# Expert tokens and outputs kept in slot order in DRAM by indirect transfers, in place of one-hot matmuls, with a reworked second mixer layer

## What was changed

**Experts.** Two DRAM tensors are new, `x_slots` and `y_slots` (2 rounds x 8 experts x 128 slots x 1024). GpSimd writes each token's normed row to the two slots it was given, by four indirect DMAs (two picks x two token tiles), with row numbers that VectorE's `pick_rows` works out. SyncE's `load_slots` loads the next expert's 128 rows into half of `xn`, behind the ninth tile (n = 8) of the expert before, and `turn_slots` transposes them on TensorE, where `gather` stood. The first expert keeps the one-hot gather (`gather_first`). GpSimd stores `ye` of each expert but the last to `y_slots`; ScalarE waits for that store before it writes `ye` again. In the last expert GpSimd gathers each token's two rows from `y_slots` (four indirect DMAs into `xn`), VectorE adds them by gate at half tiles 8 and 24 (`add_picked`), and only the last expert's output goes through `comb`, `combT` and `back_to_tokens`.

**Zeros.** At the start of layer 1, behind its two small clears, GpSimd clears `hT[:, 0:4]` (128x1024), stores it to all 16 blocks of `x_slots`, stores 16 rows of it to `y_slots` and waits for that last store; `rstd_of_norm(2)` comes behind the wait.

**Layer 1.** The output projection is split: 96 fp32r products by `half_tokens`, with heads split to `c1_hi` (ScalarE) and `c1_lo` (VectorE) and four more weight halves split by `hi` and `lo`. The decay uses split `GT` in fp32r and a bf16 mask: six products in place of four. The gate products use a split `wif`. Of the copies of queries and keys VectorE takes the odd heads. SyncE's first six expert tiles wait on other events, since both output tiles are now split too.

**The diff, cut.**

```diff
@@ SyncE, load_expert
-                    if j < RING - LAYER_RING:
+                    if j == 0:
+                        sp.wait_ge(tiles_used, 1)
+                    elif j == 1:
+                        sp.wait_ge(llo_ready, N_OUT1 + 3)
+                    elif j == 2:
+                        sp.wait_ge(llo_ready, HALVES)
+                    elif j < RING:
                         sp.wait_ge(lsplit_used, HALVES)
-                    elif j < RING:
-                        sp.wait_ge(tiles_used, j - LAYER_RING + 1)
...
+                    if n == N_SLOTS and not final:
+                        sp.wait_ge(slots_filled, 16 * 2 * TT)
+                        sp.wait_ge(disp_done, passed(pair, q, 2, 2))
+                        load_slots(r, e + 1, 1 - q)
+            def load_slots(r, e, parity):
+                rows = x_slots[(slice(0, 1) if r is None else bass.ds(r, 1)), bass.ds(e, 1), :, :]
+                sp.dma_start(xn[:, parity, :], rows.rearrange("a b s d -> (a b s) d")).then_inc(xg_in[parity], 16)
@@ GpSimd
             pool.wait_ge(res_added, 8)
             pool.memset(upad1[:, :, 0:PAD1], 0.0).then_inc(pads_ready, 1)
             pool.memset(v_aug[:, :, :, P:P + 1], 1.0).then_inc(pads_ready, 1)
+            zeros = hT[:, 0:4, :].rearrange("p a b -> p (a b)")
+            pool.memset(zeros, 0.0).then_inc(zeros_ready, 1)
+            pool.wait_ge(zeros_ready, 1)
+            for r in range(ROUNDS):
+                for e in range(NE):
+                    pool.dma_start(x_slots[r, e, :, :], zeros).then_inc(slots_zeroed, 16)
+            pool.dma_start(y_slots[0, NE - 1, 0:16, :], zeros[0:16, :]).then_inc(ye_stored, 16)
+            pool.wait_ge(ye_stored, 16)
             rstd_of_norm(2)
...
             rstd_of_norm(3)
+            pool.wait_ge(slots_zeroed, 16 * ROUNDS * NE)
+            pool.wait_ge(xn_ready, 2 * 4)
+            pool.wait_ge(picks_ready, 1)
+            for t in range(TT):
+                for pick in range(2):
+                    n = pick * TT + t
+                    pool.indirect_dma_start(out=x_rows[:, :], out_offset=bass.IndirectOffsetOnAxis(ap=slot_row[:, n:n + 1], axis=0),
+                                            in_=xn[:, t, :], in_offset=None).then_inc(slots_filled, 16)
+            def store_or_sum(r, pair, q, e, final):
+                if not final:
+                    pool.wait_ge(ye_left, passed(pair, q, 1, 1))
+                    pool.wait_ge(ye_right, passed(pair, q, 1, 1))
...
+                    pool.dma_start(rows.rearrange("a b s d -> (a b s) d"), ye[0:CAP, :]).then_inc(ye_stored, 16)
+                    return
...
+                for pick in range(2):
+                    if pick:
+                        pool.wait_ge(picked_added, at_end(r, 2 * TT, TT))
+                    for t in range(TT):
+                        n = pick * TT + t
+                        pool.indirect_dma_start(out=xn[:, t, :], out_offset=None, in_=rows,
+                                                in_offset=bass.IndirectOffsetOnAxis(ap=sum_row[:, n:n + 1], axis=0)
+                                                ).then_inc(picked_in[t], 16)
@@ ScalarE: queries and keys, heads, experts
             for h in range(H):
+                if h % 2:
+                    continue
...
+                if h == 4:
+                    hi(N_OUT1 + 2)
...
+            hi(N_OUT1 + 3)
+            heads_hi(3)
...
+                act.wait_ge(ye_stored, passed(pair, q, 16, 16))
                 act.activation(ye[0:CAP, 0:512], ps[2][0:CAP, :], ACT.Copy).then_inc(ye_left, 1)
@@ VectorE
+            link(dve.tensor_copy(GT_hi[:, :], GT[:, :]))
+            dve.tensor_tensor(GT_lo[:, :], GT[:, :], GT_hi[:, :].bitcast(F32), ALU.subtract).then_inc(gtsplit_ready, 1)
+            lo(N_OUT1)
+            lo(N_OUT1 + 1)
...
+            for h in range(1, H, 2):
+                dve.wait_ge(qk1_ready, h + 1)
+                b = (6, 7, 1, 2)[h % 4]
+                dve.tensor_copy(qT1[:, h, :], ps[b][:, 0:T])
+                dve.tensor_scalar(kT1[:, h, :], ps[b][:, T:2 * T], P ** -0.5, None, ALU.mult).then_inc(qk1_dve, 1)
+                if h == 5:
+                    lo(N_OUT1 + 2)
...
+            lo(N_OUT1 + 3)
+            heads_lo(3)
...
-                    if u in (U_ADD, U_ADD + 2):
-                        add_rows(r, pair, q, 0, u // 2)
                     if not final:
-                        if u == U_ROUTE:
-                            route_columns(pair, q, e + 1)
-                        if u == U_ROUTE + 2:
-                            route_slots(pair, q, 1)
-                        if u == U_ROUTE + 8:
-                            route_gates(pair, q, 1)
...
+                    else:
+                        if u == U_COMB:
+                            last_gates(r)
+                        if u in U_PICK:
+                            add_picked(r, U_PICK.index(u))
...
-                dve.memset(ye[:, :], 0.0).then_inc(ye_left, 1)
-                dve.memset(combT[:, 0:P], 0.0).then_inc(ye_right, 1)
-                dve.memset(combT[:, P:T], 0.0).then_inc(combT_ready, 1)
...
                 for u in range(SPLITS - 1):
                     lo_expert(first, 0, u)
                 for b in range(2):
                     gathered_lo(first, 0, 0, b)
+                if r is None:
+                    pick_rows()
+                round_gates(r)
                 all_experts(dve, r, expert)
@@ TensorE
-                pe.matmul(e[:, 0:T], neg_sel[:, h, :].bitcast(F32), GT[:, :], start=True, stop=False)
-                pe.matmul(e[:, 0:P], ident[:, :], mask_kq[:, :], start=False, stop=True)
...
+                pe.matmul(e[:, 0:T], neg_sel[:, h, :], GT_hi[:, :], start=True, stop=False)
+                pe.matmul(e[:, 0:T], neg_sel[:, h, :], GT_lo[:, :], start=False, stop=False)
+                pe.matmul(e[:, 0:P], ident_b[:, :], mask_kq[:, :], start=False, stop=True)
...
-            out_proj(T_OUT1, catT1, (3, 1, 2, 0))
+            pe.wait_ge(hclo_ready, 4)
+            half_tokens(N_OUT1, (1, 2), c1_split, proj_ready, frees=False)
+            turn_heads(2)
+            half_tokens(N_OUT1 + 1, (3, 0), c1_split, proj_ready)
+            turn_heads(3)
+            pe.wait_ge(hclo_ready, 8)
+            half_tokens(N_OUT1 + 2, (1, 2), c1_split, proj_ready)
+            half_tokens(N_OUT1 + 3, (3, 0), c1_split, proj_ready)
...
+            def turn_slots(pair, q, ahead):
+                parity = (q + ahead) % 2
+                pe.wait_ge(xg_in[parity], (pair + ahead) * 16)
+                for k in range(KD):
+                    last = pe.transpose(ps[5 + k // 4][:, (k % 4) * CAP:(k % 4 + 1) * CAP], xn[:, parity, k * P:(k + 1) * P], ident[:, :])
...
-                    if u in (U_ADD, U_ADD + 2):
-                        back_to_tokens(r, pair, q, 0, u // 2)
...
                     if u == U_GATHER and not final:
-                        gather(pair, q, 1)
+                        turn_slots(pair, q, 1)
```

More of the change, by code:

```diff
@@ L27 @@
 I32 = mybir.dt.int32
+U32 = mybir.dt.uint32
 BF16 = mybir.dt.bfloat16
@@ L107, in bass_hybrid_trunk @@
     halves += [(t, h) for t in range(T_U, T_QK1) for h in range(2)]
+    N_OUT1 = len(halves)
+    halves += [(T_OUT1 + t, h) for h in range(2) for t in range(2)]
     HALVES = len(halves)
@@ L765, in _ @@
                     p = (h - 5) // 2 if h < 9 else 2
[L766 to L769, removed]
+                    heads_hi(p)
+            hi(N_OUT1 + 3)
+            heads_hi(3)
             norm_squares(3)
@@ new lines, in add_picked @@
+            def add_picked(r, pick):
+                if pick:
+                    dve.wait_ge(picked_added, at_end(r, 2 * TT, TT))
+                for t in range(TT):
+                    dve.wait_ge(picked_in[t], at_end(r, 2 * 16, 16 * (pick + 1)))
+                    n = pick * TT + t
+                    dve.scalar_tensor_tensor(out=xres[:, t, :], in0=xn[:, t, :], scalar=picks[:, GATE, n:n + 1],
+                                             in1=xres[:, t, :], op0=ALU.mult, op1=ALU.add).then_inc(picked_added, 1)
@@ L1265, in turn @@
                         if frees and k == 0 and t == 0:
-                            last.then_inc(tiles_used, 1)
+                            last.then_inc(lsplit_used, 1)
                         if t == TT - 1 and k % 2:
@@ L1312, in turn_heads @@
                 if p >= 2:
-                    pe.wait_ge(hcT_act, 2 * (p - 1))
+                    pe.wait_ge(hclo_ready, 2 * (p - 1))
                 for k in (2 * p, 2 * p + 1):
                     for t in range(TT):
-                        last = pe.transpose(ps[(7, 0)[p % 2]][:, (k % 2) * T + t * P:(k % 2) * T + (t + 1) * P],
+                        last = pe.transpose(ps[(7, 0, 7, 4)[p]][:, (k % 2) * T + t * P:(k % 2) * T + (t + 1) * P],
                                             hc[:, t, k * P:(k + 1) * P], ident[:, :])
                 last.then_inc(hcT_ready, 1)
-            def out_proj(t0, src, banks):
```

(32 more changed lines are left out.)

220 lines of the change are left out of this document (153 added, 67 removed).

## The program it belongs to

```python
# layer 1 (odd): mLSTM, per-head norm, output projection
x = x + odd_mixer(rms_norm(x, l1_norm1_g), ...)      # ends in: hc.reshape(b, s, 1024) @ l1_w_out
x = x + moe_swiglu(rms_norm(x, l1_norm2_g), l1_router, l1_e_gate, l1_e_up, l1_e_down)
return rms_norm(x, final_norm_g)

def moe_swiglu(h, router, e_gate, e_up, e_down):
    top_vals, top_idx = lax.top_k(h @ router, 2)
    gates = jax.nn.softmax(top_vals, axis=-1)
    combine = jnp.sum(one_hot(top_idx, 8) * gates[..., None], axis=-2)
    for e in range(8):                               # e_gate, e_up (1024, 3584), e_down (3584, 1024)
        y = y + combine[..., e:e+1] * swiglu(h, e_gate[e], e_up[e], e_down[e])
```

## The kernel as it stood

| | before |
|---|---|
| median of 3 runs, us | 1554.01 (1553.1 to 1562.33) |
| the profiled execution, us | 1552.57 |
| its span, us | 1550.7 |
| TensorE busy, us | 1490.0 (96%), 7476 instructions |
| VectorE busy, us | 1143.8 (74%), 976 |
| ScalarE busy, us | 956.2 (62%), 861 |
| GpSimd busy, us | 49.0 (3%), 73 |
| moved by DMA | 423.57 MB, mean 273 GB/s |

### One profiled run, no edit

How to read it: one execution, slowest core, us unless ns; L and a number is a source line. 1 busy time by engine, 2 the same in 40 slices (tenths; PEclk the granted TensorE clock), 3 DMA queues, 4 the chain that set the end, 5 groups by cost and what they waited for, 6 DMA issues and landing times.

```text
span 1550.7 us, 19045 instructions
## 1 busy us (share of the span) xinstructions
PE 1490.0 (96%) x7476; PEld 1229.3 (79%) x7476; DVE 1143.8 (74%) x976; ACT 956.2 (62%) x861; POOL 49.0 (3%) x73
## 2 busy tenths in 40 slices
PE   6998999998998799999999999999999999999996
PEld 6977899988874588878878878878887887887884
DVE  5864554544632688889789888978988988988885
ACT  4434444335541577767777777777777777777773
POOL 7200000000000000000000000000000000000000
PEclk9998999999999899999999999999999999999998
DMA  9511455553551499999999989989999999998970
GB/s 283 186 55 55 150 177 189 192 190 124 174 218 55 152 348 371 335 337 379 341 330 365 364 325 361 377 324 338 371 337 338 375 344 340 364 360 325 368 283 29
DMA packets 200416, 423.57 MB, mean 273 GB/s; under 512 B 7216, under 2 KB 44296, under 8 KB 200328
## 3 DMA queue, kind: packets, MB, share of 16 engines
q1 hardware_dynamic: 200184, 421.80, 74.9%
q10 hardware_dynamic: 144, 0.52, 0.1%
HBM read 421.26 MB, written 1.05 MB: 272 GB/s over the span
## 4 chain that ended last, share of the span: by engine, by line
PE 90%; ACT 4%; DVE 3%; issue 2%; DMA 0%; POOL 0%; DVEq 0%; POOLq 0%; ACTq 0%; SPq 0%
PE bank L1656 19%; PE bank L1639 12%; PE bank L1643 12%; PE bank L1642 12%; PE bank L1342 7%; PE bank L1343 7%; PE bank L1344 7%; PE bank L1621 2%; PE bank L1334 2%; PE bank L1608 2%; ACT w_hi L784 2%; PE bank L1668 2%; PE bank L1448 1%; ACT l_w L621 1%; DVE l_w L886 1%
## 5 line engine op out<-in xcount | busy, mean ns | idle before, releaser
L1157 DVE TENSOR_TENSOR w_lo<-ring,w_hi 128x2048 fp32r<-128x2048 f32 x336 | 768.1, 2291 | 136.9 <-ACT w_hi L784 136.1
L784 ACT ACTIVATE w_hi<-ring 128x2048 fp32r<-128x2048 f32 x336 | 644.1, 1918 | 172.9 <-PE bank L1639 130.6
L1639 PE MATMUL bank<-w_hi,x_hi 128*128 128x512 f32 x896 | 357.7, 399 | 2.5 <-issue 1.6
L1643 PE MATMUL bank<-w_hi,x_lo 128*128 128x512 f32 x896 | 349.1, 390 | 0.0
L1642 PE MATMUL bank<-w_lo,x_hi 128*128 128x512 f32 x896 | 348.8, 389 | 0.0
L886 DVE TENSOR_TENSOR l_w<-ring,l_w 128x2048 fp32r<-128x2048 f32 x59 | 135.3, 2294 | 122.2 <-ACT l_w L621 122.1
L1639 PEld LDWEIGHTS bank<-w_hi,x_hi 128*128 128x128 f32 x896 | 168.3, 188 | 43.0 <-issue 8.7
L1642 PEld LDWEIGHTS bank<-w_lo,x_hi 128*128 128x128 f32 x896 | 168.3, 188 | 37.5 <-issue 3.8
L1643 PEld LDWEIGHTS bank<-w_hi,x_lo 128*128 128x128 f32 x896 | 168.2, 188 | 35.7
L1342 PE MATMUL bank<-n_hi,l_w 128*128 128x256 f32 x544 | 154.8, 285 | 5.1 <-DVE l_w L886 4.6
L621 ACT ACTIVATE l_w<-ring 128x2048 fp32r<-128x2048 f32 x59 | 112.8, 1914 | 70.1 <-PE bank L1342 64.0
(11 more groups left out here) (277 smaller groups left out, 1348.6 us busy)
## 6 DMA issues: line engine op xcount, KB each, us to landing
ring<-in_l_e_gate_dram SPq DMA_DIRECT2D x56, 2048.0 KB, 8.8
ring<-in_l_e_up_dram SPq DMA_DIRECT2D x56, 2048.0 KB, 9.1
ring<-in_l_e_down_dram SPq DMA_DIRECT2D x56, 2048.0 KB, 9.2
ring<-in_l_w_in_dram SPq DMA_DIRECT2D x12, 1024.0 KB, 7.9
ring<-in_l_w_gate_dram SPq DMA_DIRECT2D x11, 1024.0 KB, 5.2
ring<-in_l_w_up_dram SPq DMA_DIRECT2D x11, 1024.0 KB, 7.7
ring<-in_l_w_in_dram SPq DMA_DIRECT2D x5, 2048.0 KB, 7.9
ring<-in_l_w_down_dram SPq DMA_DIRECT2D x5, 2048.0 KB, 7.7
```

Source lines behind the costliest of these rows:

```text
L784: act.activation(w_hi[:, u % SPLITS, :], half_tile(s, u % 2), ACT.Copy).then_inc(hi_ready, 1)
L1157: dve.tensor_tensor(w_lo[:, u % SPLITS, :], half_tile(s, u % 2), w_hi[:, u % SPLITS, :].bitcast(F32), ALU.subtract).then_inc(lo_ready, 1)
L1639: last = pe.matmul(o, x_hi[:, k, :], w[0][:, kk, :], start=(k == 0), stop=False)
L1643: last = pe.matmul(o, x_lo[:, k, :], w[0][:, kk, :], start=False, stop=(k == KD - 1))
```

## Timing with the edit

The kernel now needs 1.1% less time.

| us | before | after |
|---|---|---|
| median | 1554.63 (1553.1 to 1562.33) | 1536.89 (1535.09 to 1539.94) |
| the profiled execution, its span | 1552.57, 1550.7 | 1539.94, 1538.3 |
| TensorE busy | 1490.0 (96%) | 1444.7 (94%) |
| GpSimd busy | 49.0 | 82.2 |

Both medians are now of four executions. The ratio is 0.9887, 95% interval 0.9863 to 0.9911: the kernel is 0.9 to 1.4% faster. 1527 was forecast, with 1500 to 1554 as the range. The time lies in it, 10 us above the forecast.

The account below looks back on a forecast made before the run. TensorE was taken to bound the kernel, with 90% of the chain of waits. From 1552.6 us, 43 off in the experts, 9 off in the second layer and 26.5 added by GpSimd's stall gave 1527, range 1500 to 1554.

Parts of the forecast that it names:

- GpSimd's chain: Start of layer 1, near 352 us: the norm's power queues behind the zeros and their landing, +26.5 us (bounds 9 to 51).
- R1: Rival at the zeros: the seventeenth transfer does not wait for them, stall 9 us, kernel 1510 us; chance 0.12.
- R2: Rival at the zeros: GpSimd's issues count, not data; at 2.85 us each stall 51, kernel 1552 us; chance 0.13.
- The experts: Eight experts: 49 us saved on gathers, scatters and combine transposes, 6 back as waits, net 43 saved.
- R3: Rival in the experts: transfer rate becomes the bound, at 349 GB/s 351 MB take 1006 us, kernel 1566; chance 0.07.
- R4: Rival in the first expert: SyncE's wait for four scatters holds up weight tiles, TensorE stands 57 us, kernel 1584; chance 0.08.
- the 18 us in hand: Experts' weight ring: a tile lands about 18 us before its use, taken as cover for added transfers and SyncE's waits.
- The second layer: Layer 1, 440 to 530 us: cheaper gate products, decay and output projection, less added waits, sum -9 us (bounds -14 to 0).
- Step (b): Decay of a head in layer 1: split values and bf16 mask, -0.75 us a head, -6 us in all.
- Step (c): Layer 1's output projection: 36.4 to 32 us, -4.4; VectorE's third split ahead of the last head's copy adds +2.4.
- Step (a): Layer 1's gate products: 16 fp32 instructions become 16 fp32r ones, -1.5 us.
- The forecast's own case: Whole kernel: stall 18 to 40 us, experts saving 35 to 48, time 1508 to 1546 us; chance 0.60.

## Review

### Why the prediction came out as it did

**GpSimd's chain** was right in place, mechanism and size: +25.9 against +26.5. Half the bytes took off 10.8 us, so the data count. R1 (the small store does not wait for the zeros) is refuted by the landing order, R2 (dear issues) by 0.54 us an issue. From the first issue to the last landing the trace has 25.2 us, the first 3.7 shared with a weight tile. The Trainium skill, DMA: Bandwidth & Descriptors, "Anatomy of one DMA", gave an estimate of 21 us. The trace disagrees, at 25.2 us.

**The experts** were right in sum: -39.8 against -41. A gather's place fell to 0.79 us (0.8 forecast). Six experts in the middle save 6.2 us each; I had 2.7 + 3.4 + 0.1 - 0.7 = 5.5, as I took a wait of 0.7 at each end, and only three gaps of 0.7 to 1.5 us (from start to start) were there in the six. The last saves 0.8 in place of some 5.4: I priced the wait for the gathered rows and not VectorE's four additions of 1.24 us, behind which TensorE stood twice, nor the clock behind the second, which cost some 1.6 us. Spread out, the additions held up no product. So the sum came out right partly by luck: 4.4 us better in the middle and 4.6 worse in the last expert.

**The transfers** (R3) did not bound: 375 to 380 GB/s with TensorE busy, 395 when its stream was shorter. The Trainium skill, DMA: Bandwidth & Descriptors, "Specifications", sets a limit of about 358 GB/s to what one core gets from memory. The trace disagrees with it, at 375 to 395 GB/s. R4 did not come, though its wait did: GpSimd was busy with the four scatters from 561.74 to 570.4 us, and the last landed at 579.03, 11.5 us after its issue (median of the four 7.0). SyncE waited 6.7 us for it, issued the load behind it at 579.29 and the next weight tile at 579.82. That is under the 18 us in hand, and no weight split waited for a transfer.

**The second layer** is where the forecast failed: -3.0 of the forecast -10.7, and 3.4 us shorter from the first head to the first gather where some 8 were to show. Step (b) was right per head: at full clock a head takes 2.50 in place of 3.20 us (-0.7, forecast -0.75). Step (c) named the right instruction, the third split ahead of the copy of the last head, and gave it +2.4; the hole grew by 2.3. What failed is that price: it took the wait for the whole cost. Behind the hole the clock fell, and the heads that ran at the lower level cost 6.0 us, all that (b) had won. I had counted 2 us for just such a slow start at the output projection, one stage later, and did not ask the same of the heads. Step (a) was right: 16 products in 2.03 us against 3.63.

**Chances.** The forecast's own case (stall 18 to 40, experts 35 to 48) is what came. The kernel is faster by 1.1%, just past the 1% that I had set; with an interval from 0.9% that stays close. The range held the time; the case's own upper end of 1546 did so too.

### What to carry to other kernels

A hole in TensorE's stream can have two prices, the wait and the clock behind it: here 2.3 and 6.0 us. The second is not fixed: behind the same hole of 3.1 us the heads took 24.5 to 28.9 us in five traces, against 21.5 without it. Where a change lengthens a wait in a stretch of many small products, price the stretch behind it at the lower clock too, and look whether the late instruction can go behind the urgent one. The small transfer behind the large ones on GpSimd's queue landed last here, 16.5 us after its issue, so what the critical path needs goes to the engine first and the bulk stores second: that one move was worth 24.9 us here, more than all that the change itself brought.

### What the runs showed of the hardware that I had not expected

- Indirect transfers kept GpSimd much longer than plain ones of the same 512 KB: 1.09 to 2.87 us each for the scatters, 1.88 to 4.94 for the gathers, against 0.54.
- The granted clock can fall with TensorE busy on both sides of a hole of only 0.80 us, as in one of three traces of the same kernel; behind a hole of 3.1 us at this place it fell in all five traces that had one, for 6.8 to 17.1 us. Behind the hole in the last expert (2.49 us from start to start) it fell in after and four variants and stayed up in two.
- The same TensorE work ahead of it (layer 0) varied by up to 3.7 us between traces of nearly the same code.
